# Expert weights in 2 MB loads of 16 KB rows, one expert's w1 and w3 after the other's, with the residual sum in permuted order

### What is the reference?

```python
x = layer_norm(ALPHA * x + merged @ w_o[i], ln1_g[i], ln1_b[i])
xt = x.reshape(T, D)
combine = grouped_top2_combine(xt, w_router, b_router).astype(x.dtype)
moe = jnp.zeros_like(xt)
for e in range(N_EXPERTS):
    he = jax.nn.silu(xt @ w1[i, e]) * (xt @ w3[i, e])
    moe = moe + combine[:, e:e + 1] * (he @ w2[i, e])
ple = jax.nn.sigmoid(x @ w_ple_gate[i]) * (p[i] @ w_ple[i])
x = layer_norm(ALPHA * x + moe.reshape(B, S, D) + ple, ln2_g[i], ln2_b[i])
```

### What was edited?

w1 and w3 are loaded 512 rows of an expert at a time: 2 MB, each partition taking four consecutive rows of D, that is 16 KB in one piece. The order of a pair is w1 then w3 of expert 0, then w1 and w3 of expert 1. In each matmul pair the two column halves of PE hold the same 64 tokens and take the two halves of FF. w2 keeps its 8 KB rows; the two experts' loads of a step share one slot. The slots are 9 of 2 MB in place of 18 of 1 MB, and 6 in the loop in place of 12. The gate's panels come in two loads of 2 MB in place of four of 1 MB.

So that contiguous columns of the token matrix match the rows on a partition, the sum before the first layer norm is stored in permuted order in the bias memory (`Z`), and the accumulator takes `X`. The first item's slot is now `X`, and it is loaded after the last eviction of the output projection. Expert 0's product and half of `turn_hidden` come in the middle of the up steps, and half of the next gather ahead of the second half of `turn_hidden`.

```diff
-RING_LOOP = 12
+RING_LOOP = 6
-PAIR = 2 * 3 * W1C
-UPS = 2 * W1C
+UPS = 16
+STEPS = UPS + W1C
+PW = 2 * CW
-FIRST_SLOTS = [14, 15, 6, 7, 8, 9, 10, 11, 12, 13, 2, 3, 4, 5, 0, 1, 16, 17]
-LENT = (10, 11, 12, 13, 14, 15, 16, 17)
+FIRST_SLOTS = [7, 3, 4, 5, 6, 1, 2, 0, 8]
+LENT = (5, 6, 7, 8)
...
-        acc = biasB[:, :, :].rearrange("q h k -> q (h k)").rearrange("q (t d) -> q t d", t=TT)
+        VB = QKT[:, 24:32, :].rearrange("q a b -> q (a b)").rearrange("q (t d) -> q t d", t=TT)
+        acc = X
+        Z = biasB[:, :, :].rearrange("q h k -> q (h k)").rearrange("q (t d) -> q t d", t=TT)
...
-                m, q, e = c // (2 * W1C), c // 2 % W1C, c % 2
-                expert = bass.ds(pair * 2 + e, 1)
-                if m < 2:
-                    return (w1, w3)[m][0][expert, 2 * P * q:2 * P * (q + 1), :].rearrange("e (p k) n -> p e (k n)", k=2)
-                return w2[0][expert, P * q:P * (q + 1), :].rearrange("e (k p) n -> p (e k) n", p=P)
+            def load_step(n, pair, u):
+                done = experts_in[ITEM_SLOT[n]]
+                if u < UPS:
+                    e, w, q = u // 8, (w1, w3)[u // 4 % 2], u % 4
+                    sp.dma_start(item_kn(n, PW), w[0][bass.ds(pair * 2 + e, 1), 4 * P * q:4 * P * (q + 1), :]
+                                 .rearrange("e (p i) n -> p e (i n)", i=4)).then_inc(done, 16)
+                else:
+                    for e in range(2):
+                        sp.dma_start(item_kn(n, CW, CW * e, CW), w2[0][bass.ds(pair * 2 + e, 1), P * (u - UPS):P * (u - UPS + 1), :]
+                                     .rearrange("e (k p) n -> p (e k) n", p=P)).then_inc(done, 16)
...
             sp.wait_ge(units_used, 4 * K_MOE)
-            for n in range(16, 18):
-                load_item(n)
+            load_item(8)
+            sp.wait_ge(ev_dve, P_O + NP_ + 1)
+            load_item(0)
...
+            def silu(it, e):
+                act.wait_ge(weights_used, it(STEPS, 8 * e + 4))
+                act.activation(HS[:, PANEL * e:PANEL * e + PANEL], PS[:, B_H1 + e, :], ACT.Silu).then_inc(silu_ready, 1)
...
-            def up(it, pair, m, c):
-                for e in range(2):
-                    pair_arrived(it, pair, 2 * (W1C * m + c) + e)
-                for q in range(2):
+            def up(it, pair, u):
+                pair_arrived(it, pair, u)
+                e, m, q = u // 8, u // 4 % 2, u % 4
+                w = item_kn(step_of(it, pair, u), FF)
+                for i in range(4):
                     for f in range(2):
-                        for e in range(2):
-                            k = chunk_of(it, pair, 2 * (W1C * m + c) + e)
-                            mm = pe.matmul(PS[SLOTS * e:SLOTS * e + SLOTS, (B_H1, B_H3)[m] + f, :],
-                                           XG[:, 2 * c + q, SLOTS * e:SLOTS * e + SLOTS],
-                                           slot_kn(k, FF)[:, q, PANEL * f:PANEL * f + PANEL],
-                                           start=(c == 0 and q == 0), stop=(c == W1C - 1 and q == 1), skip_group_check=True)
-                mm.then_inc(weights_used, 2)
+                        mm = pe.matmul(PS[SLOTS * f:SLOTS * f + SLOTS, (B_H1, B_H3)[m] + e, :],
+                                       XG[:, 4 * q + i, SLOTS * e:SLOTS * e + SLOTS], w[:, i, PANEL * f:PANEL * f + PANEL],
+                                       start=(q == 0 and i == 0), stop=(q == 3 and i == 3), skip_group_check=True)
+                mm.then_inc(weights_used, 1)
...
-                turn_hidden(it)
+                    if u == (12 if first else 10):
+                        turn_hidden(it, 0)
+                if not final:
+                    pe.wait_ge(ht_act, it(1, 1))
+                    gather(it, 1, 0, (0, 2))
+                turn_hidden(it, 1)
                 pe.wait_ge(ht_act, it(1, 1))
                 pe.wait_ge(ht_dve, it(1, 1))
...
                     down(it, pair, c)
                     if c == 0:
-                        gather(it, 1, 0)
+                        gather(it, 1, 0, (1, 3))
...
-                for t in ((slice(0, TT),) if j < NP_ - 1 else (slice(0, 1), slice(1, 2))):
-                    xs = X[:, t, PANEL * j:PANEL * j + PANEL]
-                    dve.scalar_tensor_tensor(out=xs, in0=xs, scalar=ALPHA, in1=PS[:, b + t.start:b + t.stop, :],
-                                             op0=ALU.mult, op1=ALU.add).then_inc(ev_dve, 1)
+                c = slice(PANEL * j, PANEL * j + PANEL)
+                for t in range(TT):
+                    last = dve.scalar_tensor_tensor(out=in_fours(Z[:, t, c]), in0=in_order(X[:, t, c]), scalar=ALPHA,
+                                                    in1=in_order(PS[:, b + t, :]), op0=ALU.mult, op1=ALU.add)
+                    if t == TT - 1 or j == NP_ - 1:
+                        last.then_inc(ev_dve, 1)
```

More of the change, by code:

```diff
@@ L71, in expert_items @@
     for pair in range(1 + GATED):
[L72 to L78, removed]
+        for u in range(STEPS):
+            items.append(("e", pair, u))
+            if pair >= 1 and u in (8, 12):
+                items.append(("g", pair - 1, (u - 8) // 4))
+            if pair >= 1 and u == 14:
+                items.append(("p", pair - 1))
     return items
@@ L100, in item_slots @@
     free = [(s, None) for s in FIRST_SLOTS]
-    for n in range(N_ITEMS + 2 * PAIR):
+    for n in range(N_ITEMS + 2 * STEPS):
         s, b = free[n]
@@ L104, in item_slots, with transfers, item_landing, pair_landing @@
         before.append(b)
-        if n >= len(LENT + (0,) * 10) or s not in LENT:
+        if n >= len(FIRST_SLOTS) or s not in LENT:
             free.append((s, n))
         if n < N_ITEMS and ITEMS[n] == ("p", GATED - 1):
-            free += [(10, "x1"), (11, "x1")]
+            free.append((5, "x1"))
     return slots, before
 ITEM_SLOT, ITEM_BEFORE = item_slots()
-assert all(ITEM_SLOT[N_ITEMS + c] == ITEM_SLOT[N_ITEMS + c + RING_LOOP] for c in range(PAIR))
-assert all(ITEM_BEFORE[N_ITEMS + c] == N_ITEMS + c - RING_LOOP for c in range(PAIR))
-def landing(k):
-    s = k % RING if k < K_MOE else ITEM_SLOT[k - K_MOE]
-    dense = len([j for j in range(min(k + 1, K_MOE)) if j % RING == s])
-    return 16 * (dense + (ITEM_SLOT[:k + 1 - K_MOE].count(s) if k >= K_MOE else 0))
+assert all(ITEM_SLOT[N_ITEMS + c] == ITEM_SLOT[N_ITEMS + c + RING_LOOP] for c in range(STEPS))
+assert all(ITEM_BEFORE[N_ITEMS + c] == N_ITEMS + c - RING_LOOP for c in range(STEPS))
+def transfers(n):
+    item = ITEMS[n] if n < N_ITEMS else ("e", 0, (n - N_ITEMS) % STEPS)
+    return 2 if item[0] == "e" and item[2] >= UPS else 1
+def landing(k):
+    return 16 * (k // RING + 1)
+def item_landing(n):
+    return 16 * sum(transfers(m) for m in range(n + 1) if ITEM_SLOT[m] == ITEM_SLOT[n])
+def pair_landing(n):
+    return 16 * sum(transfers(N_ITEMS + m) for m in range(STEPS) if ITEM_SLOT[N_ITEMS + m] == ITEM_SLOT[n])
 LAST_W2 = [(0, 2 * PANEL, 2 * c, 2) for c in range(4)] + [(PANEL * j, PANEL, 4 * c, 4) for j in (2, 3) for c in range(2)]
-def slot_of(k):
-    return k % RING if k < K_MOE else ITEM_SLOT[k - K_MOE]
 def item_at(*item):
-    return K_MOE + ITEMS.index(item)
+    return ITEMS.index(item)
 SLOTS = 64
@@ L289, in build @@
         scratch = nc.dram_tensor("bias_vectors", [HA + HB, VEC], F32, kind="Internal").ap()
-        weights_in = [sem(f"weights_in{s}") for s in range(18)]
+        weights_in = [sem(f"weights_in{s}") for s in range(RING)]
+        experts_in = [sem(f"experts_in{s}") for s in range(len(FIRST_SLOTS))]
         weights_used = sem("weights_used")
@@ L366, in wide, with item_slot, item_kn @@
             return a.rearrange("q a b -> q (a b)")
[L368 to L371, removed]
+        slot_at = [wide(ring[:, 2 * s:2 * s + 2, :]) for s in range(RING // 2)]
+        slot_at += [wide(QKT[:, 16:32, :]), wide(QKT[:, 0:16, :]), wide(XH32[:, :, :]), wide(XL32[:, :, :])]
+        slot_at += [wide(X[:, :, :]), W32[:, :, :, :].rearrange("q a b c -> q (a b c)")]
         def slot(k):
-            return slot_at[slot_of(k)]
+            return ring[:, k % RING, :]
         def slot_kn(k, n):
             return slot(k).rearrange("q (k n) -> q k n", n=n)
+        def item_slot(n):
+            return slot_at[ITEM_SLOT[n]]
+        def item_kn(n, width, c0=0, size=PW):
+            return item_slot(n)[:, c0:c0 + size].rearrange("q (k n) -> q k n", n=width)
         @block.sync
@@ L457, in _ @@
                     k += 1
[L458 to L461, removed]
+                    if k == K_O + 8:
+                        sp.wait_ge(units_used, 4 * K_O)
+                        load_item(3)
+                    if k == K_O + 10:
+                        load_item(4)
             assert k == K_MOE
-            for n in range(10, 16):
-                sp.wait_ge(wl_ready, 4 * (K_MOE - RING + n - 9))
+            for n in range(5, 8):
+                sp.wait_ge(wl_ready, 4 * (K_MOE - RING + 2 * (n - 4)))
                 load_item(n)
```

(111 more changed lines are left out.)

131 lines of the change are left out of this document (62 added, 69 removed).

### Where does the old version spend its time?

How to read it: one execution, slowest core, us unless ns; L and a number is a source line. 1 busy time by engine, 2 the same in 40 slices (tenths; PEclk the granted TensorE clock), 3 DMA queues, 4 the chain that set the end, 5 groups by cost and what they waited for, 6 DMA issues and landing times.

```text
span 1661.8 us, 19657 instructions
## 1 busy us (share of the span) xinstructions
PE 1570.1 (94%) x7900; PEld 930.5 (56%) x7900; DVE 577.3 (35%) x1045; ACT 442.5 (27%) x844; POOL 71.7 (4%) x78
## 2 busy tenths in 40 slices
PE   8999999999999999989999999999999979879875
PEld 7999877777688887343553463454354334333221
DVE  4555566666676666021231130221121101111005
ACT  4444455555655443020120120121031001000000
POOL 1100023222100000000000000000000000000000
PEclk9999999999999999999999999999999999999998
DMA  9755644454485854989999999999999999999996
GB/s 326 264 177 178 201 153 152 153 194 140 156 332 181 293 176 167 381 352 422 412 419 422 414 417 422 417 415 418 417 415 421 421 421 421 422 422 421 420 410 252
DMA packets 127886, 540.85 MB, mean 325 GB/s; under 512 B 10352, under 2 KB 13120, under 8 KB 80192
## 3 DMA queue, kind: packets, MB, share of 16 engines
q1 hardware_dynamic: 126224, 533.37, 82.1%
q0 software_dynamic: 1152, 4.24, 0.8%
q10 hardware_dynamic: 432, 2.16, 0.4%
HBM read 537.60 MB, written 2.15 MB: 325 GB/s over the span
## 4 chain that ended last, share of the span: by engine, by line
PE 72%; DMA 23%; DVE 2%; issue 1%; ACT 1%; SPq 0%; POOL 0%; DVEq 0%; ACTq 0%
PE PS L836 29%; DMA ring<-in_w 14%; PE PS L1087 13%; PE PS L1100 11%; PE PS L812 8%; PE PS L1061 4%; DMA ring<-in_w_ple_gate 3%; DMA QKT<-in_w_ple_gate 1%; DMA VB<-in_w_ple_gate 1%; DMA XH_too<-in_w 1%; DMA QKT<-in_w 1%; PE PS L907 1%; PE PS L928 1%; PE PS L1153 1%; PE PS L918 1%
## 5 line engine op out<-in xcount | busy, mean ns | idle before, releaser
L1250 DVE TENSOR_TENSOR WL<-ring,WH 128x512 fp32r<-128x512 f32 x392 | 271.9, 701 | 198.8 <-ACT WH L554 195.2
L554 ACT CAST WH<-ring 128x512 fp32r<-128x512 f32 x392 | 241.6, 620 | 237.0 <-PE PS L836 154.8
L1087 PE MATMUL PS<-ring,gates 128*64 128x512 f32 x1040 | 257.1, 596 | 20.9 <-DMA ring<-in_w 20.0
L836 PE MATMUL PS<-WH,XH 128*128 128x512 f32 x576 | 230.3, 400 | 2.4 <-DVE WL L1547 1.9
L836 PE MATMUL PS<-WH,XL 128*128 128x512 f32 x576 | 224.6, 390 | 0.0
L836 PE MATMUL PS<-WL,XH 128*128 128x512 f32 x576 | 224.4, 390 | 0.0
L1087 PE MATMUL PS<-QKT,gates 128*64 128x512 f32 x600 | 202.5, 596 | 15.8 <-DMA VB<-in_w 8.1
L1087 PEld LDWEIGHTS PS<-ring,gates 128*64 128x64 f32 x1040 | 82.3, 136 | 172.4 <-issue 172.4
L1100 PE MATMUL PS<-ring,gates 128*64 128x512 f32 x560 | 137.1, 601 | 5.1 <-DVE gates L1629 2.1
L836 PEld LDWEIGHTS PS<-WH,XH 128*128 128x128 f32 x576 | 108.1, 188 | 42.2 <-DVE WL L1547 10.2
L1087 PEld LDWEIGHTS PS<-QKT,gates 128*64 128x64 f32 x600 | 60.8, 136 | 115.4 <-issue 115.4
(11 more groups left out here) (249 smaller groups left out, 1583.7 us busy)
## 6 DMA issues: line engine op xcount, KB each, us to landing
ring<-in_w SPq DMA_DIRECT2D x210, 1024.0 KB, 18.7
QKT<-in_w SPq DMA_DIRECT2D x105, 1024.0 KB, 18.6
ring<-in_w_in SPq DMA_DIRECT2D x66, 1024.0 KB, 5.2
VB<-in_w SPq DMA_DIRECT2D x35, 1024.0 KB, 18.4
XH_too<-in_w SPq DMA_DIRECT2D x28, 1024.0 KB, 23.5
ring<-in_w_o SPq DMA_DIRECT2D x16, 1024.0 KB, 5.1
ring<-in_w_ple_gate SPq DMA_DIRECT2D x10, 1024.0 KB, 20.7
ring<-in_w_pa SPq DMA_DIRECT2D x8, 1024.0 KB, 5.3
```

The source lines that it names most:

```text
L554: act.copy(WH[:, n % UBUF, :], slot(k)[:, UNIT * q:UNIT * q + UNIT]).then_inc(wh_ready, 1)
L836: mm = pe.matmul(ps[:, t, :], a, b, start=(first and q == 0 and i == 0), stop=(last and q == count - 1 and i == 2), skip_group_check=True)
L1087: mm = pe.matmul(PS[SLOTS * e:SLOTS * e + SLOTS, (B_H1, B_H3)[m] + f, :], XG[:, 2 * c + q, SLOTS * e:SLOTS * e + SLOTS], slot_kn(k, FF)[:, ...
L1250: dve.tensor_tensor(WL[:, n % UBUF, :], slot(k)[:, UNIT * q:UNIT * q + UNIT], WH[:, n % UBUF, :].bitcast(F32), ALU.subtract).then_inc(wl_r ...
```

### How long did it take before?

| what | value |
|---|---|
| median of 3 runs | 1665.02 us (1664.21 to 1665.37) |
| the profiled execution | 1663.64 us, span 1661.8 us |
| PE busy | 1570.1 us (94%) |
| DVE, ACT busy | 577.3 us (35%), 442.5 us (27%) |
| bytes moved by DMA | 540.85 MB, mean 325 GB/s over the span |
| chain of waits, shares | PE 72%, DMA 23%, DVE 2% |
| expert matmuls of the up steps (L1087) | 596 ns each, two column halves side by side |
| expert load of 1 MB, issue to landing | 18.4 to 18.7 us (median) |

### What did the forecast say?

The prediction took the load stream, not TensorE, to bound the kernel. From 1665 us it took 5 for row rate and 6 for the standstill, added 1 for loss: 1655 us, range 1645 to 1664.

### What happened to the run time?

The kernel needs nearly the same time, 0.49% less.

The changed kernel takes 1655.98 us (median of 5 runs, 1655.26 to 1657.39) where the kernel before takes 1664.21 us (5 runs). The ratio is 0.9951 with an interval of 0.9940 to 0.9963: 8.2 us faster, 0.5%. The profiled execution took 1655.26 us, its span is 1653.4 us. TensorE (PE) is busy 1568.0 us (95%); the chain of waits that ended last is 77% PE and 20% DMA.

A forecast was written before the change was run, and what follows sets the result against it.

The forecast's parts named there:

- The stream bounds this stage: From 800 to 1600 us the DMA engines are busy throughout at 418 to 421 GB/s; the load stream bounds, not TensorE.
- the tail: End of the kernel: untouched, as the last w2 loads keep their row sizes and the arithmetic behind them is the same.
- 16 KB rows are 0.9% faster, 5 us: w1 and w3 loads, 268 MB: 16 KB rows run at 425 GB/s, so 637 us becomes 632.
- The standstill at 720 to 740 us, 6 us: First pair, stream at 274 GB/s instead of 421: slots come free about 5 us earlier, regaining 6 of 7 us lost.
- Later pairs have the same wait, but there the stream stays full.: Pairs after the first: same wait as at 720 to 740 us, but the stream stays full; no gain counted.
- The loss of 1 us for strided evictions and the late first load: At 640 to 660 us, DMA 0.17 busy: strided evictions and the item loaded after the last one fit; 1 us allowed.

### Why the time came out as predicted, and its reasons only in part

The measured cause is the rate of the weight stream: w1 and w3 in one 2 MB load of 16 KB rows per step instead of 8 KB rows. With those rows alone put back to 8 KB (two 1 MB loads) the kernel took 1664.40 us beside 1664.58 us before the change; with them it takes 1655.98 us. In two other settings the same rows were worth 8.3 us (gate panels in two loads: 1660.55 without, 1652.24 with) and 6.1 us (next pair's gather whole behind the first down step: 1665.74 without, 1659.68 with). Everything else in the change comes to nothing on balance (ratio 0.9999, 0.9990 to 1.0008): it gains some 3 us in the first pair of experts and loses about as much in the four pairs with gate panels.

- **The stream bounds this stage.** The prediction said that TensorE waits for loads from 800 us on and that only bytes per microsecond, standstills or the tail count. That held: apart from what happens in the first pair, each kernel's time followed the GB/s of its two long stretches (740 to 1270 us and 1270 to 1580 us). That the tail is untouched held too: from the landing of the last load to the end it took 38.2 us before and 38.1 us after.
- **16 KB rows are 0.9% faster, 5 us.** Right in kind, too small in size. From the rates of 2, 4 and 8 KB rows the prediction expected 425 GB/s. (Its own rates give 268 MB at 421 and at 425 GB/s as 638 and 632 us, 6 us and not 5.) A stretch with w1 and w3 alone moved 428 GB/s, where the kernel before moved 422 in such a stretch, 1.4% more. Over both long stretches the rate fell from 418 to 414 and from 426 to 421 GB/s when the rows were put back, 5.1 + 3.6 = 8.7 us. The Trainium skill's page "DMA: Bandwidth & Descriptors", section "Where 436 GB/s comes from", puts the ceiling of the paths into on-chip memory at 435.2 GB/s; the 428 GB/s of this trace stays below it, and by that figure an estimate of at most 1.7% (435.2 / 428) is left for still longer rows, which no run here tried. For loads from HBM the same section lets the HBM side bind sooner, at about 358 GB/s per core; this kernel, alone on one core, was measured at 418 to 428 GB/s, and the measurement decides.
- **The standstill at 720 to 740 us, 6 us.** The prediction had slots come free 5 us earlier, by half of the gather in the wait and the first expert's turning ahead of the last up steps. This step failed in size and in part of its cause. The standstill vanished (274 GB/s became 420), but between 680 and 700 us the stream now moved 348 instead of 418 GB/s; the transposes of the residual sum stand between the up steps there, which were later before (that these are the reason was not tested). Net, 29.9 MB instead of 28.3 MB moved from 660 to 740 us, 3.7 us, in which a part of the faster rows is contained (29.7 MB with 8 KB rows and the gate panels in halves). Nor was the split gather needed to fill the gap: with the whole gather back behind the first down step the stream still moved 419 GB/s there. With the split gather the first down step ended only 2.3 us earlier than before (722.29 us instead of 724.55); with the whole gather in its old place, and with 8 KB rows, it ended 4.8 us earlier (719.75), and the time between last up and first down step was 2.3 us instead of 6.9. What the change leaves in that kernel is the earlier SiLU, product and turning of the first expert, the part of the prediction's cause that fits; no run put it back alone.
- **"Later pairs have the same wait, but there the stream stays full."** The prediction counted nothing there for the reordering. Wrong. With the whole gather back behind the down step the kernel took 1659.68 us, 3.7 us more by the ratios, and its gated pairs moved 416 instead of 418 GB/s. In the kernel before their stream had no 4 us window under 385 GB/s; in the changed kernel it fell to 346, 274 and 199 GB/s at the end of three of the four pairs, by a new wait that the change itself had made (the last point of this list). Whether the split gather would still matter with that wait gone was not tested.
- **The loss of 1 us for strided evictions and the late first load.** No delay was seen in the changed kernel: its first up step started at 652.95 us, before at 653.06 us. But in the profiles of its six variants, which leave this part alone, it started between 653.1 and 654.2 us, so a delay of 1 us is neither shown nor excluded. The two evictions did take 0.6 us longer (1.92 us instead of 1.29).
- **What the prediction did not have: the gate panels.** The change also loads them 2 MB at a time, and the first matmul of a panel waits for the whole. That wait grew from 1.9 to 12.4 us in the four pairs. PE then frees slots 3 us later, and at the end of three of the four pairs the stream goes short (199 GB/s from 1128 to 1132 us). With the panel in two 1 MB loads with a semaphore each, the wait was 2.1 us, the stream 421 instead of 418 GB/s (3.8 us in 530 us), and the kernel took 1652.24 us, 3.7 us less by the medians and 2.8 us less by the ratios.

So the sum of 5 + 6 - 1 = 10 us met 8.2 us with other terms: 8.7 us by the rate, 3.7 us in the first pair, 3.7 us lost to the gate panels. That the total came so near was luck: a term too large, a term too small and a term left out made up for one another. 8.7 + 3.7 - 3.7 = 8.7 us agrees with 8.2 us within the rounding of GB/s to whole numbers, where 1 GB/s in 530 us is 1.3 us.

Not separated: row length and transfer size. The kernel with 8 KB rows also had two 1 MB loads per step in place of one of 2 MB, so its 8.4 us (1664.40 against 1655.98) belong to both together. That the length of a row matters by itself in 1 MB loads is seen in the kernel before, whose 1 MB loads moved 400, 414 and 421 GB/s with rows of 2, 4 and 8 KB, but the step to 16 KB was only made with the transfer doubled.

### What carries over to other kernels?

In a stage bound by its weight stream, count the length of the contiguous row first: the long rows, with the larger loads that brought them, were worth all of the 0.5% here, and the reordering of the work around them nothing on balance. When loads are made larger, look at each consumer that waits for a whole load: one side stream that came along, the gate panel at 2 MB, cost about as much as the reordering gained in the first pair, and a second semaphore for its first half brought it back. A stretch where DMA is full in the profile before is no proof that it stays full after; ask for the change's own new waits in it.

### What did the runs show of the hardware?

Rows of 2, 4, 8 and 16 KB in the same stream ran at 400, 414, 422 and 428 GB/s, the first three in 1 MB loads, the last in 2 MB loads: from 8 to 16 KB there was still a gain, of 1.4%. The 8 KB pieces of the experiment lay 16 KB apart in HBM, those of the kernel before next to each other, and both streamed at 421 GB/s from 1270 to 1580 us. VectorE's output with neighbouring elements 512 bytes apart was slower: the two evictions of the last panel took 1.92 us in the chain where, written side by side and in place, they took 1.29 us before. The first expert step began within 1.2 us of the same time in all profiles (652.95 to 654.2 us, before 653.06).
